# First modulation matmuls as four 256-column pieces, deferred second gate logits, and a bias added from a DMA'd row

**Profile.** The page is one execution under the profiler, slowest core; times in us unless marked ns, Lnnn a source line. Parts: engine busy times, 40 slices in busy tenths (PEclk is TensorE's granted clock), DMA queues, the critical chain, the costliest instruction groups (busy, mean ns, idle before and its releaser), DMA issues.

```text
span 2390.1 us, 37400 instructions
## 1 busy us (share of the span) xinstructions
PE 2303.4 (96%) x15545; PEld 2044.0 (86%) x15545; DVE 1461.6 (61%) x2030; ACT 1045.6 (44%) x1425; POOL 43.4 (2%) x53
## 2 busy tenths in 40 slices
PE   5898999999999999999999999999999999999987
PEld 1556888899888999779999988999978999999976
DVE  2235756478476578766887855666665544476654
ACT  2234233354555543344444433444454444454434
POOL 2000000012000000000000000000000000000000
PEclk9998999999999999999999999999999999999999
DMA  9845766455344477866777655555545566443454
GB/s 361 309 159 159 229 207 207 143 163 144 124 146 128 159 238 275 290 209 192 223 248 254 220 188 189 187 180 184 185 153 188 164 198 195 135 131 126 128 171 148
DMA packets 249256, 456.44 MB, mean 191 GB/s; under 512 B 18867, under 2 KB 43761, under 8 KB 247936
## 3 DMA queue, kind: packets, MB, share of 16 engines
q1 hardware_dynamic: 246496, 442.47, 57.4%
q0 software_dynamic: 2016, 7.40, 0.8%
q10 hardware_dynamic: 576, 4.19, 0.5%
HBM read 451.91 MB, written 2.10 MB: 190 GB/s over the span
## 4 chain that ended last, share of the span: by engine, by line
PE 88%; DVE 5%; ACT 2%; DVEq 1%; issue 1%; DMA 1%; SPq 1%; ACTq 0%
PE psum L636 77%; DVE fast L1904 1%; PE psum L613 1%; PE psum L1145 1%; PE psum L1037 1%; DVE sbuf L1952 1%; ACT fast L1307 1%; DMA sbuf<-in_w_ada 1%; PE psum L705 1%; PE psum L888 1%; PE psum L943 1%; DVE fast L1924 1%; PE psum L1175 1%; PE psum L962 1%; SPq L512 1%
## 5 line engine op out<-in xcount | busy, mean ns | idle before, releaser
L636 PE MATMUL psum<-fast,fast 128*128 128x256 f32 (+3 forms) x13536 | 2045.7, 312 | 28.4 <-DVE fast L1904 21.1
L636 PEld LDWEIGHTS psum<-fast,fast 128*128 128x128 f32 (+2 forms) x13536 | 1858.1, 190 | 205.8 <-issue 50.7
L1904 DVE TENSOR_TENSOR fast<-sbuf,fast 128x1024 fp32r<-128x1024 f32 (+5 forms) x669 | 782.6, 1176 | 747.8 <-ACT fast L1307 740.8
L1307 ACT ACTIVATE fast<-sbuf 128x1024 fp32r<-128x1024 f32 (+4 forms) x673 | 679.9, 1016 | 1046.0 <-PE psum L636 976.2
L1952 DVE SCALAR_TENSOR_TENSOR sbuf<-sbuf,sbuf 128x512 f32<-128x512 f32 x210 | 157.9, 752 | 18.6 <-issue 1.3
L1307 ACT ACTIVATE sbuf<-psum 128x512 f32<-128x512 f32 (+6 forms) x189 | 87.4, 484 | 121.6 <-PE psum L705 55.5
L1924 DVE TENSOR_TENSOR fast<-sbuf,fast 128x512 fp32r<-128x512 f32 (+1 forms) x61 | 53.4, 876 | 4.5
L613 PE MATMUL psum<-sbuf,sbuf 128*128 128x128 f32 (+2 forms) x221 | 39.6, 287 | 12.0 <-DMA sbuf<-in_consts 10.2
L613 PEld LDWEIGHTS psum<-sbuf,sbuf 128*128 128x128 f32 (+2 forms) x221 | 26.1, 144 | 27.3 <-DMA sbuf<-in_consts 10.2
L1683 ACT ACTIVATE sbuf<-psum,sbuf 128x256 f32<-128x256 f32 x88 | 44.1, 551 | 0.0
L1922 DVE CAST fast<-sbuf 128x512 fp32r<-128x512 f32 (+1 forms) x61 | 31.4, 516 | 18.4 <-ACT sbuf L1386 12.3
(11 more groups left out here) (258 smaller groups left out, 1012.5 us busy)
## 6 DMA issues: line engine op xcount, KB each, us to landing
sbuf<-in_w_ada SPq DMA_DIRECT2D x192, 512.0 KB, 4.8
sbuf<-in_w_up SPq DMA_DIRECT2D x176, 512.0 KB, 4.2
sbuf<-in_w_in SPq DMA_DIRECT2D x154, 512.0 KB, 3.8
sbuf<-in_w_down SPq DMA_DIRECT2D x88, 512.0 KB, 4.3
sbuf<-in_w_gate SPq DMA_DIRECT2D x64, 512.0 KB, 3.5
sbuf<-in_w_out SPq DMA_DIRECT2D x64, 512.0 KB, 5.1
sbuf<-in_w_proj_gla SPq DMA_DIRECT2D x16, 512.0 KB, 4.9
sbuf<-in_w_proj_diff SPq DMA_DIRECT2D x16, 512.0 KB, 6.2
```

The costliest lines, as they stand in the source:

```text
L636: last = mm(out, lhsT, rhs, start=first and key not in opened, stop=end, skip_group_check=True)
L1307: return A(out, in_, ACT.Copy, scale=scale)
L1904: last = tt(lo, raw, hi.bitcast(F32), ALU.subtract)
```

**Old kernel.**

| what | value |
|---|---|
| median of 3 runs (lowest to highest) | 2390.61 us (2389.35 to 2394.05) |
| the profiled execution, its span | 2392.2 us, 2390.1 us |
| busy share PE, DVE, ACT, POOL | 96%, 61%, 44%, 2% |
| 20 to 40 us: PE busy, DMA rate, PE clock | 15.17 us, 383 GB/s, 1.00 |
| 60 to 80 us: the same | 16.93 us, 228 GB/s, 0.91 |
| 100 to 120 us: the same | 18.67 us, 334 GB/s, 0.99 |
| 120 to 140 us: the same | 17.36 us, 202 GB/s, 0.83 |
| 140 to 160 us: the same | 20.00 us, 132 GB/s, 1.00 |
| 200 to 220 us: the same | 16.66 us, 175 GB/s, 0.83 |
| 220 to 240 us: the same | 16.03 us, 131 GB/s, 0.83 |

**Reference program.**

```python
mod = silu(c) @ w_ada + b_ada                  # 6 parts of 2048: shift, scale, gain; shift, scale, gain; the same for c_ctx
h  = rms_norm(x, norm1_w)  * (1 + scale) + shift      # tokens;  hc the same for the context
q, k, v, r, a_f, a_b, dq, dk, dv = split(h @ w_in)    # w_in: 2048 x 6176; a_f, a_b are 16 columns each
log_a = log_sigmoid(a_f @ w_a_up_f + b_a_f) / 16      # 512 columns; the same backwards with a_b
# gated linear attention + differential attention, projected, gated, @ w_out
x = x + g1 * mixed                             # g1: third part of mod
x = x + g2 * conv_ffn(rms_norm(x, norm2_w) * (1 + scale2) + shift2)    # g2: sixth part
# second layer: MLA, NSA and memory attention, output projection, final rms_norm
```

**Change tried.** A w_ada chunk is multiplied by four matmuls of 256 columns, one on each column group, where there were two of 512; the row sums are then 256 wide, ScalarE copies half as much, and the fold is two matmuls where it was four. The squares of the tokens, their scaling and turning come earlier in the order; odd turned tiles are copied by ScalarE, even ones by VectorE; the context half of the modulation goes from ScalarE to VectorE; tokens are split in eighths (two tiles) where it was quarters. The key chunks take other places, and five of eight stand inside the w_ada chunks. The gate columns are computed twice, on 64 rows, so that two logit matmuls of 32 rows lie on different row groups; the backward direction's logits move from beside gv0 to beside gv1. For parts 16 to 23 of the modulation the bias is loaded over all partitions by DMA into g1b and g2b, VectorE adds the folded sum, and the factor 0.5 moves into the residual; four matmuls for each part are gone.

```diff
-KEYS_AFTER = {(3, 3): 0, (3, 7): 1, (5, 3): 2, (5, 7): 3}
+KEYS_AFTER = {(3, 4): 0, (3, 7): 1, (5, 3): 2, (5, 6): 3, (7, 3): 4}
+ROWS_BANK = [4, 0, 4, 6, 4, 6, 4, 6]
...
+            pool.wait_ge(S("diff_pv_done"), 8)
+            pool.dma_start(g1b, dram["b_ada"][0:1, 2 * D:3 * D].to_broadcast([P, D])).then_inc(S("spread_bias"), 16)
...
+            pool.wait_ge(S("x1_slices"), 8)
+            pool.dma_start(g2b, dram["b_ada"][0:1, 5 * D:6 * D].to_broadcast([P, D])).then_inc(S("spread_bias"), 16)
...
                 for j in range(2):
                     k = 2 * i + j
-                    last = mm(bank(rows_bank(a))[32 * (k % 4):32 * (k % 4) + 32, :], csil[:, k, :], w[:, j, :], start=k < 4,
-                              stop=k >= 12, skip_group_check=True)
+                    for h in range(2):
+                        r = slice(64 * j + 32 * h, 64 * j + 32 * h + 32)
+                        last = mm(bank(ROWS_BANK[a], 0, T)[r, :], csil[:, k, :], w[:, j, T * h:T * h + T], start=k < 2,
+                                  stop=k >= 14, skip_group_check=True)
...
-                    for m in range(4):
+                    columns = bank(5, 0, 8).rearrange("p (h m j) -> p m h j", h=2, m=2)
+                    for m in range(2 if a < 8 else 4):
...
-                    mm(bank(5), C("ones"), sums, start=True, stop=False, skip_group_check=True)
-                    for m in range(4):
-                        tile = ADA_COLS[a] // P + m
-                        last = mm(bank(5, m * P, P), C("ident", 96)[:, tile:tile + 1].to_broadcast([96, P]),
-                                  bnat[0:96, :], start=False, stop=m == 3, skip_group_check=True)
+                    last = mm(bank(5), C("ones"), sums, start=True, stop=True)
...
             ada_fold(7)
-            for j in range(4, 8):
-                pe.wait_ge(S("h_ready"), j // 2 + 1)
+            for j in range(len(KEYS_AFTER), 8):
+                pe.wait_ge(S("h_ready"), j + 1)
                 gemm_chunk("gk", j, both_sides)
...
-                            mm(bank(6 + j % 2), wup[:, d, (j % 4) * P:(j % 4 + 1) * P], ga, start=True, stop=True
+                            r = slice(32 * (j % 2), 32 * (j % 2) + 32)
+                            mm(bank(6 + j % 2), wup[r, d, (j % 4) * P:(j % 4 + 1) * P], ga[r, :], start=True, stop=True
                                ).then_inc(S("z_ready"), 1)
                         yield
-                    yield
-                    yield
+                    for _ in range(6):
+                        yield
...
-                copy(rows[a % 2], bank(rows_bank(a))).then_inc(S("ada_rows_copied"), 1)
+                copy(rows[a % 2][:, 0:T], bank(ROWS_BANK[a], 0, T)).then_inc(S("ada_rows_copied"), 1)
...
+            def spread_keep(a):
+
+                n = (a - 16) % 4
+                if n == 0:
+                    dve.wait_ge(S("spread_bias"), 16 if a == 16 else 32)
+                dve.wait_ge(S("ada_folded"), a + 1)
+                dst = (g1b if a < 20 else g2b)[:, 512 * n:512 * n + 512]
+                tt(dst, dst, bank(5), ALU.add).then_inc(S("g1_kept" if a < 20 else "g2_kept"), 1)
...
+            def split_tokens(q, r):
+
+                k = 4 * q + 2 * r
+                for x in range(k, k + 2):
+                    ts(X[:, 1, 1, x, :], X[:, 1, 1, x, :], amod[:, 1, x:x + 1], ada[:, x, 1:2], ALU.mult, ALU.add)
+                dve.wait_ge(S("h_modulated"), 2 * q + r + 1)
+                dve.drain()
+                hi, lo = (XR[:, :, part, k:k + 2, :] for part in range(2))
+                split_values(hi, lo, X[:, :, 1, k:k + 2, :]).then_inc(S("h_ready"), 1)
...
-                    tt(otmp[:, 2 * (n % 2) + t, :], src, gain[:, c], ALU.mult).then_inc(emptied, 1)
+                    stt(otmp[:, 2 * (n % 2) + t, :], src, 0.5, gain[:, c], ALU.mult, ALU.mult).then_inc(emptied, 1)
```

More of the change, by code:

```diff
@@ L50 @@
 CONSTS = [("ident", 128), ("ones", 128), ("blk64", 128), ("rot16", 128), ("rot32", 128), ("cos2d", T), ("sin2d", T),
-          ("cmprel", 32), ("cmpmask", 32), ("levels", 7 * P), ("rowsel", 2),
+          ("cmprel", 32), ("cmpmask", 32), ("levels", 7 * P), ("rowsel", 4),
           ("cos1d", T), ("sin1d", T), ("rel", 2 * T)]
@@ L106, in shape_constants @@
                                   for s in LEVELS[1:]], axis=1))
-    put("rowsel", p[:, None] % 32 == np.arange(2)[None, :])
+    put("rowsel", (p[:, None] % 32 == np.arange(4)[None, :] % 2) & (p[:, None] // 32 % 2 == np.arange(4)[None, :] // 2))
     return c
@@ L387, in half @@
             at = M_HL + (st.nth[g] % HALVES) * 2 * SLOT_WORDS + part * SLOT_WORDS
-            n = 2 if (w, col) == ("w_in_2", 1024) else 1
+            n = 2 if (w, col) in (("w_in", 3072), ("w_in_2", 1024)) else 1
             return areaR(at, SLOT_WORDS)[0:kp, 0:kt * width * n].rearrange("p (k n) -> p k n", k=kt)
@@ L395, in pieces @@
             views = [ring(g), half(g, 0), half(g, 1)]
-            if (w, col) == ("w_in_2", 1024):
-                return [[views[0].unsqueeze(2).to_broadcast([P, kt, 2, 64])]
+            if (w, col) in (("w_in", 3072), ("w_in_2", 1024)):
+                return [[views[0].unsqueeze(2).to_broadcast([P, kt, 2, width])]
                         + [x.rearrange("p k (a n) -> p k a n", a=2) for x in views[1:]]]
@@ L422, in build @@
         tmp = Y(11280, 2048)
-        ga = Y(11280 + 512, 512)[0:32, :]
+        ga = Y(11280 + 512, 512)[0:64, :]
         qtmp = Y(11280 + 1024, 1024)
-        wup = Y(11280 + 1024, 2, 512)[0:32, :, :]
+        wup = Y(11280 + 1024, 2, 512)[0:64, :, :]
         rows = [Y(13328, 512), Y(22176, 512)]
@@ L489, in build @@
         onat = area(M_X, 2, D)
[L491 to L495, removed]
         block = ctx.enter_context(nc.Block())
@@ L552, in _ @@
             pool.wait_ge(S("cleared"), 2)
-            pool.dma_start(wup[0:16, 0, :], dram["w_a_up_f"]).then_inc(S("wup_loaded"), 16)
-            pool.dma_start(wup[16:32, 1, :], dram["w_a_up_b"]).then_inc(S("wup_loaded"), 16)
+            for r in (0, 32):
+                pool.dma_start(wup[r:r + 16, 0, :], dram["w_a_up_f"]).then_inc(S("wup_loaded"), 16)
+                pool.dma_start(wup[r + 16:r + 32, 1, :], dram["w_a_up_b"]).then_inc(S("wup_loaded"), 16)
             for lv in range(9):
@@ L697, in ada_chunk @@
                 pe.wait_ge(S(st.landed(g)[0]), st.landed(g)[1])
[L698 to L701, removed]
+                if i == 0 and a == 3:
+                    pe.wait_ge(S("tokens_turned_dve"), 8)
+                elif i == 0 and a > 1:
+                    pe.wait_ge(S("ada_rows_copied"), a - 1)
                 w = ring(g)
@@ L716, in ada_fold @@
                     if a:
-                        pe.wait_ge(S("ada_kept"), a - 1 if 4 < a < 8 else a)
-                    for m in range(4):
+                        pe.wait_ge(S("ada_kept"), a)
+                    columns = bank(5, 0, 8).rearrange("p (h m j) -> p m h j", h=2, m=2)
+                    for m in range(2 if a < 8 else 4):
                         if a < 8:
-                            last = mm(bank(columns_bank(a), 2 * m, 2), sums[:, m * P:(m + 1) * P], C("rowsel"), start=True, stop=True)
+                            last = mm(columns[:, m, :, :], sums[:, m * P:(m + 1) * P],
+                                      C("rowsel").rearrange("p (h j) -> p h j", h=2), start=True, stop=True)
                         else:
@@ L751, in turn_tokens @@
                     if n >= 2:
-                        pe.wait_ge(S("tokens_turned"), n - 1)
+                        pe.wait_ge(S("tokens_turned_act" if n % 2 else "tokens_turned_dve"), n // 2)
                     for k in range(4):
@@ L763, in _ @@
                     next(turning, None)
+                    if (a, i) == (1, 1):
+                        pe.wait_ge(S("consts_loaded"), 16)
+                        pe.wait_ge(S("lambda_products"), 1)
+                        for h in range(2):
+                            last = mm(bank(6 + h, 0, 1), C("ones")[64 * h:64 * h + 64, :],
+                                      small[64 * h:64 * h + 64, 0:1], start=True, stop=True)
+                        last.then_inc(S("lambda_summed"), 1)
+                        pe.wait_ge(S("lambda_exps"), 1)
+                        turning = turn_tokens()
                     if a and i == 1:
@@ L794, in gate_logits @@
                     for n in (4 * d, 4 * d + 2):
-                        for j in (n, n + 1):
[L796 to L800, removed]
-                            mm(bank(6 + j % 2), wup[:, d, (j % 4) * P:(j % 4 + 1) * P], ga, start=True, stop=True
+                        if n == 0:
+                            pe.wait_ge(S("bank_emptied0"), 2)
+                            pe.wait_ge(S("wup_loaded"), 64)
+                        else:
+                            pe.wait_ge(S("z_read"), n)
+                        for j in (n, n + 1):
+                            r = slice(32 * (j % 2), 32 * (j % 2) + 32)
```

(96 more changed lines are left out.)

**Outcome.** The kernel now needs 1.4% less time.

The changed kernel takes 2358.44 us (median of 4 runs, 2355.38 to 2363.95), the kernel before, measured beside it, 2391.92 us (2389.35 to 2394.05). The ratio is 0.9862, with a 95% interval of 0.9851 to 0.9874, so 30 to 36 us are gone. The profiled execution took 2355.38 us, with a span of 2353.5 us; against the span of 2390.1 us before that is 36.6 us. It was the fastest of its four, so this is 3 us more than the 33.5 us between the medians.

The account below looks back on a forecast made before the run. TensorE, busy 96% of the span, was taken as the bound, the first stage by the w_ada stream; 13 (first stage) + 4 (logit pairs) + 5 (waits) + 8 (bias) = 30 us gave 2361 us, range 2350 to 2374.

Parts of the forecast that it names:

- First stage: Start to the end of the gate columns: earlier tokens, one more key chunk, cheaper copy and fold save 13 us, bounds 6 to 18.
- the stream's lost 8 us: First stage, 60 to 80 us: DMA sagged from 383 to 228 GB/s; tokens ready earlier give back 8 us.
- the key chunk: First stage: one key chunk more moves ahead of the last w_ada chunk, into TensorE's wait, saving 5.5 us.
- the copy and fold: First stage: cheaper copy and fold of the row sums give about 1 us.
- they overlap: First stage: the savings overlap in part, since the freed wait pays for the chunk; 13 us taken of 14.5.
- the freed wait of 7.1 us: First stage, just before the last w_ada chunks: TensorE waits 7.1 us for a transfer, room for the key chunk.
- The narrower w_ada matmuls lie under the stream: First stage: the smaller w_ada matmuls themselves lie under the w_ada stream; no saving counted for them.
- Gate logits side by side: Gates: four pairs of logit matmuls at 1.91 us each, run side by side on separate row groups, save half, 4 us.
- The waits behind the logits: 200 to 240 us: backward logits beside gv1 close about 5 us of some 7 us idle, at clock 0.83.
- the two steps of the gates: Gates: logit pairs side by side save 4 us, and backward logits beside gv1 close about 5 us of waits.
- The bias: Modulation folds: 64 fp32 bias matmul instructions cost TensorE 8 us, all of which come back; VectorE takes eight additions instead.
- The other side: Finer interleaving makes TensorE wait in order, losing some 15 us; logits and additions delay weight splits: 2396 us; slower, chance 0.02.

**Why the prediction was right, and where its steps were not.**

**The outcome.** 2361 us was forecast, in 2350 to 2374, and 2358.44 us was measured (ratio 0.9862). The main cause is the first stage, from the start to the end of the gate columns, in which the modulation weights w_ada stream in. It ends at 148.4 us instead of 163.4 us, 15.0 of the 36.6 us by which the profiled span shrank, because the tokens are ready before TensorE needs them, so that it holds up the stream of w_ada far less, and because one more key chunk of 5.5 us is done inside that stream. With the tokens' squares and scaling put back in their old place, and the turning put back as well or left where it is, the kernel took 2369.4 and 2371.9 us, 11.7 and 13.4 us more than the change; in the second the DMA rate between 40 and 60 us fell to 192 GB/s from 386. With the fifth key chunk alone put back behind the stream it took 2365.4 us, 6.9 us more.

**First stage: forecast 13 us, measured 15.0.** The terms were right one by one: the stream's lost 8 us came back as 8.8 us (the last w_ada chunk is done at 119.85 us instead of 128.64), the key chunk gave 5.56 us (27.51 us of chunks behind the stream instead of 33.07), the copy and fold 0.7 us. The step that failed was that they overlap, because the freed wait of 7.1 us would pay for the chunk. That wait was misread: 7.1 us was the length of the transfer, and TensorE waited for a transfer for 1.9 us of it. They add in full: TensorE's wait for w_ada did not shrink but grew, from 11.9 to 21.7 us, since the stream is the bound and TensorE now runs ahead of it, so there was room left for the key chunk. Single reversals don't add as neatly: 11.6 us for the tokens (with the turning put back) and 6.0 us for the chunk make 17.6, not 15.0. Of the 2.6 us between them, 1.6 us are what the stage gains when the w_ada matmuls are made wide again; the last 1.0 us isn't explained. The finer split of the tokens, the sharing of copies between ScalarE and VectorE and the places of the other key chunks were not put back one by one.

**The narrower w_ada matmuls lie under the stream: right.** With two matmuls of 512 columns again, and the old copy and fold, the kernel took 2358.75 us, ratio 0.9861, the same as the change to within some 4 us, and its first stage ended 1.6 us earlier. Four chunks back to back cost 1.92 us in wide and 1.91 us in narrow pieces; only a chunk alone among other work is cheaper in narrow ones, 0.57 us instead of 0.98. The time so saved became idle time, 21.7 us of waits instead of 12.9, and the key chunk behind the last of those waits ran at a lower clock, 7.64 us at 0.55 to 0.77 instead of 5.67 us at 1.00.

**Gate logits side by side: forecast 4 us, measured 3.4.** A pair of 32-row logit matmuls takes 1.06 us on two row groups instead of 1.91 us one behind the other; four pairs make 3.4 us. The Trainium skill, "TensorE: Matmul & The Clock Gate", Part 3 on packing small matmuls, says that matmuls on different row groups run concurrently; this trace agrees, with a factor of 1.8 for a pair.

**The waits behind the logits: forecast 5 us of closed waits; the step that failed.** TensorE's waits in the stretch of values and keys fell only from 9.6 to 7.8 us. But before, two waits of 3.3 and 4.0 us were each followed by 5 to 10 us at a granted clock of 0.63 to 0.69, part of it at the lower level of 1.2 GHz, and the instructions behind them took 1.9, 1.2 and 2.7 us longer than at 2.4 GHz. After the change the waits there are 1.8 and 2.9 us, and the clock stays at 1.00. So some 5.8 us are the clock's and 1.8 us the waits', 7.6 us against the 5 us forecast: the prediction priced the idle time alone, which gave a third of that, and that the two steps of the gates together came near their sum (9 us forecast, 10.6 measured) was luck. With the backward logits beside the first values job again, all else of the change kept, the kernel took 2365.4 us, 7.4 us more, and both the long waits (4.8 and 4.0 us) and the clock of 0.57 and 0.66 behind them came back. The same page of the Trainium skill, in its section on loop structure, says that TensorE goes cold, to its lower clock, when there is a long DMA wait between the matmuls. Here the waits were for ScalarE and VectorE, and the traces agree for those of 3.3 to 4.8 us; of three waits of 2.8 us at the same place of three kernels, one had the fall behind it and two had not.

**The bias: forecast 8 us.** The bias matmuls were eight instructions in each of the eight late folds (the sums of the modulation over the partitions). Without them, at 1.02 us for eight, 8.2 us are saved. In the traces the two stretches with the folds are shorter by 10.3 us, and by 8.3 us when what the lower clock took in either, by an estimate from its rows, is set aside. Put alone into the kernel before, the same edit gained 5 us (ratio 0.9980, 0.9970 to 0.9989), so that in timed runs this term by itself is smaller than forecast. In that run's trace a wait of 2.8 us was followed by a clock of 0.66 over 10 us, where the two other kernels kept 1.00 behind an equal wait; that costs about 3 us; that this is the whole of the difference is argued from one execution, not shown. The additions on VectorE didn't delay the weight splits: TensorE's waits for those were 7.5 us, against 8.2 before.

**The other side, not borne out.** Splitting the tokens in eighths did not make TensorE wait in order: in the first 148 us its trace has no wait for split tokens, where the kernel before had 5.6 us. Nor does the forecast's 2396 us follow from its own steps: 15 us lost and every saving cancelled would be about 2406 us.

**What to carry to other kernels.**

In a stage bounded by a stream of weights, count the time for which the multiplying engine is held longer than the ring's slots last; that time is lost to the stream for good. Put other work into the engine's waits rather than making its own work shorter: a shorter matmul under a stream became idle time, and some of that cost clock. Read a wait from the engine's own idle rows: a transfer of 7.1 us in the chain of waits stood for 1.9 us in which TensorE waited for one. Price a long wait on TensorE with what comes behind it: the waits of 3.3 to 4.8 us here cost another 1.4 to 3.1 us each through the lower clock, so that shifting a side job by a few steps can be worth twice the waits that it closes.

**What the runs showed of the hardware that was not expected.**

- Less work on TensorE can slow the rest: with the wide w_ada matmuls it was busy 132.9 us of the first 160 and the key chunk behind the last wait took 5.67 us, with the narrow ones 126.2 us and 7.64 us, and the kernel's time was the same (ratios 0.9861 and 0.9862).
- A row of short waits can go with a low clock as one long one does: between single w_ada chunks, with seven waits of 0.2 to 2.6 us, 6.0 us in all, the granted clock was 0.50 from 110 to 120 us.
- The same wait does not always cost the same: behind 2.79 us the clock fell to 0.66 in one kernel, behind 2.77 and 2.81 us at the same place of the program it stayed at 1.00 in two others.
- With 32-column weights, back to back on all four column groups, fp32 matmuls of 512 and of 256 columns cost the same for the same work: a chunk of w_ada takes 0.48 us in two wide pieces or in four narrow ones. When it stands alone between transposes it takes 0.98 us in wide and 0.57 us in narrow pieces.
